# A hybrid decoder step: scale chunks ahead of the u projection, shift added behind it, and convolution states stored from a contiguous block

**Trace summary.** The page is one execution under the profiler, slowest core; times in us unless marked ns, Lnnn a source line. Parts: engine busy times, 40 slices in busy tenths (PEclk is TensorE's granted clock), DMA queues, the critical chain, the costliest instruction groups (busy, mean ns, idle before and its releaser), DMA issues.

```text
span 621.4 us, 8785 instructions
## 1 busy us (share of the span) xinstructions
PE 525.6 (85%) x3452; PEld 313.3 (50%) x3452; DVE 262.0 (42%) x596; ACT 112.8 (18%) x213; POOL 84.6 (14%) x122
## 2 busy tenths in 40 slices
PE   0459999799999989999976999999997768787791
PEld 0448898588888877445553443333332223232240
DVE  5349928896146310565447132322332122101356
ACT  4601180010000153232121111111111001100011
POOL 1000053000011221121111111111111011100002
PEclk9988999999999999999997799999999999989986
DMA  8999024968659759643498499999999999997543
GB/s 278 347 423 281 6 14 95 187 233 323 258 199 51 157 200 401 246 141 119 170 365 373 127 374 419 417 416 417 414 416 418 416 418 414 417 400 283 192 200 143
DMA packets 35961, 173.44 MB, mean 279 GB/s; under 512 B 6860, under 2 KB 9132, under 8 KB 23552
## 3 DMA queue, kind: packets, MB, share of 16 engines
q1 hardware_dynamic: 28032, 153.44, 67.3%
q0 software_dynamic: 7888, 19.43, 10.3%
HBM read 164.13 MB, written 15.41 MB: 289 GB/s over the span
## 4 chain that ended last, share of the span: by engine, by line
PE 56%; SPq 24%; DMA 11%; DVE 5%; issue 2%; ACT 1%; POOL 0%; DVEq 0%; POOLq 0%; ACTq 0%
PE bank L1470 19%; SPq L428 12%; SPq L440 11%; PE bank L1608 9%; DMA arena<-in_w_ada 6%; PE bank L1726 6%; DMA arena<-in_w_exp 4%; PE bank L1755 3%; PE bank L1454 3%; PE bank L1599 3%; PE bank L1656 2%; PE bank L1784 2%; PE bank L1567 1%; PE bank L1561 1%; PE bank L1526 1%
## 5 line engine op out<-in xcount | busy, mean ns | idle before, releaser
L1726 PE MATMUL bank<-arena 128*64 128x512 f32 x512 | 114.3, 594 | 14.8 <-DMA arena<-in_w_exp 13.5
L1470 PE MATMUL bank<-arena 128*128 128x272 f32 x512 | 123.4, 402 | 3.7 <-ACT arena L710 3.7
L1470 PEld LDWEIGHTS bank<-arena 128*128 128x128 f32 x512 | 98.8, 195 | 26.1 <-issue 5.7
L930 DVE TENSOR_TENSOR arena<-arena 128x16 f32<-128x16 f32 (+15 forms) x201 | 95.5, 475 | 22.3 <-ACT arena L795 14.8
L1726 PEld LDWEIGHTS bank<-arena 128*64 128x64 f32 x512 | 40.1, 137 | 86.4 <-issue 83.2
L1755 PE MATMUL bank<-arena 128*64 128x512 f32 x256 | 61.9, 627 | 16.9 <-issue 6.6
L1608 PE MATMUL bank<-arena 128*128 128x512 f32 x128 | 56.7, 596 | 0.0
L1340 DVE TENSOR_TENSOR arena<-arena,bank 128x256 f32<-128x256 f32 x16 | 6.7, 421 | 112.5 <-ACT arena L885 112.5
L1454 PE MATMUL bank<-arena 128*32 128x128 f32 x768 | 26.8, 298 | 31.0 <-DMA arena<-in_w_ada 28.1
L1755 PEld LDWEIGHTS bank<-arena 128*64 128x64 f32 x256 | 19.4, 142 | 49.1 <-issue 39.9
L650 POOL DMA_INDIRECT expert_rows<-arena x16 | 16.2, 1012 | 198.8 <-DVE arena L1356 170.8
(11 more groups left out here) (182 smaller groups left out, 464.5 us busy)
## 6 DMA issues: line engine op xcount, KB each, us to landing
arena<-in_w_exp SPq DMA_DIRECT2D x64, 1024.0 KB, 22.8
arena<-in_w_exp SPq DMA_DIRECT2D x64, 512.0 KB, 19.0
arena<-in_w_ada SPq DMA_DIRECT2D x16, 1024.0 KB, 7.2
arena<-in_w_ada SPq DMA_DIRECT2D x4, 2048.0 KB, 20.1
arena<-in_w_in SPq DMA_DIRECT2D x4, 2048.0 KB, 15.8
arena<-in_w_out SPq DMA_DIRECT2D x2, 2048.0 KB, 13.5
arena<-expert_rows SPq DMA_DIRECT2D x4, 1024.0 KB, 7.8
arena<-in_x_prompt SPq DMA_DIRECT2D x4, 512.0 KB, 7.7
```

The lines of the kernel that those rows point to most:

```text
L930: link(V.tensor_tensor(out, a, b, op))
L1470: ins = mm(bk[:, 0:HTOK], w[:, k, P * f:P * (f + 1)], hT[:, k, HTOK * h:HTOK * (h + 1)], start=(k == 0), stop=(k == KT - 1))
L1726: ins = mm(out[CAP * e:CAP * (e + 1), :], x[:, 4 * h + kk, CAP * e:CAP * (e + 1)], slot[(2 * c + e) % NSLOT][h][:, kk, :], start=(h == 0 a ...
```

**Timings so far.**

- time, median of 3 runs: 620.4 us (620.26 to 622.63)
- profiled execution: 623.31 us, its span 621.4 us
- TensorE matmul / weight load busy: 525.6 us (85%) / 313.3 us (50%)
- VectorE / ScalarE / GpSimd busy: 262.0 us (42%) / 112.8 us (18%) / 84.6 us (14%)
- DMA moved: 173.44 MB in 35961 packets, mean 279 GB/s
- packets under 512 B: 6860

**Reference program.**

```python
mod = jax.nn.silu(c) @ w_ada + b_ada
sh1, sc1, gt1, sh2, sc2, gt2 = jnp.split(mod[:, None, :], N_MOD, axis=-1)
h = _rmsnorm(x, norm1_g) * (1 + sc1) + sh1
z = h @ w_in
gate_b, gate_c, v_in, u = jnp.split(z, [CONV_DIM, 2 * CONV_DIM, 3 * CONV_DIM], axis=-1)
conv_out, new_buf = _short_conv(gate_c * v_in, conv_buf, conv_w)
y_conv = gate_b * conv_out
y_ssm, new_re, new_im = _s5(u, s_re, s_im, ...)
merged = jnp.concatenate([_rmsnorm(y_conv, out_norm_conv_g), _rmsnorm(y_ssm, out_norm_ssm_g)], axis=-1)
x = x + gt1 * (merged @ w_out)
h = _rmsnorm(x, norm2_g) * (1 + sc2) + sh2
x = x + gt2 * _moe(h, ...)        # 32 experts, top 1 group of 4, top 2 of 8
```

**Modification.**

`STREAM` loads the scale chunks 2 and 3 and the u block first, then the shift chunks 0 and 1, then the others. `zu` is computed from tokens that are only scaled. The shift enters as a bias: `shift_products` multiplies the shift rows by the u block (`shiftW`), the result is transposed (`biasT`), and ScalarE (prompt) and VectorE (samples) add it to `u_ph`; VectorE also adds the shift to `hT` before `zc`. Chunks 0 and 1 are computed inside `zu`, chunks 4 and 5 between `zu` and `WT`, and 6 to 11 two at a time inside `zc`, `zv` and `zb` (before: 4 to 11 one per quarter of `zc` and `zv`). The last row of `mod_late` is finished behind the evictions of `zb`, and the expert loads wait until these rows are stored. The convolution states are copied to `end_p` and `end_s` and stored from there; ScalarE's squares no longer wait for these stores. VectorE adds the skip term to `g_sb` ahead of the evictions of `S`. Three spare matmuls (`keep_busy`) stand before `zu`.

```diff
-STREAM = [("ada", 0, None, "b0", None), ("ada", 1, None, "b1", None), ("ada", 2, None, "h0", None), ("ada", 3, None, "late", None),
-          ("in", 0, None, "T", None), ("ada", 4, 0, "h0", ("ada", 2)), ("ada", 4, 1, "h1", ("ada", 2)),
-          ("in", 1, None, "b0", ("ada", 0)), ("in", 2, None, "b1", ("ada", 1)), ("ada", 5, 0, "h2", ("S", (1, 3))),
-          ("ada", 5, 1, "h0", ("ada", 4)), ("ada", 6, 0, "h1", ("ada", 4)), ("ada", 6, 1, "h2", ("ada", 5)),
-          ("ada", 7, 0, "h0", ("ada", 5)), ("ada", 7, 1, "h1", ("ada", 6)), ("ada", 8, 0, "h2", ("ada", 6)),
-          ("in", 3, None, "b0", ("zc", (3, 1))), ("ada", 8, 1, "h0", ("ada", 7)), ("ada", 9, 0, "h1", ("ada", 7)),
-          ("ada", 9, 1, "h2", ("ada", 8)), ("ada", 10, 0, "h0", ("ada", 8)), ("ada", 10, 1, "h1", ("ada", 9)),
-          ("ada", 11, 0, "h2", ("ada", 9)), ("ada", 11, 1, "h0", ("ada", 10)), ("out", 0, None, "b1", ("zv", (3, 1))),
-          ("glu", 0, None, "h0", ("ada", 11)), ("out", 1, None, "b0", ("zb", (3, 1)))]
+STREAM = [("ada", 2, None, "b0", None), ("ada", 3, None, "b1", None), ("in", 0, None, "T", None), ("ada", 0, None, "h0", None),
+          ("ada", 1, None, "late", None), ("in", 1, None, "b0", ("ada", 2)), ("in", 2, None, "b1", ("ada", 3)),
+          ("ada", 4, None, "h0", ("ada", 0)), ("ada", 5, None, "late", ("ada", 1)), ("ada", 6, 0, "h0", ("ada", 4)),
+          ("ada", 6, 1, "h1", ("ada", 4)), ("ada", 7, 0, "h2", ("S", (1, 3))), ("ada", 7, 1, "h0", ("ada", 6)),
+          ("ada", 8, 0, "h1", ("ada", 6)), ("in", 3, None, "b0", ("zc", (3, 1))), ("ada", 8, 1, "h2", ("ada", 7)),
+          ("ada", 9, 0, "h0", ("ada", 7)), ("ada", 9, 1, "h1", ("ada", 8)), ("ada", 10, 0, "h2", ("ada", 8)),
+          ("out", 0, None, "b1", ("zv", (3, 1))), ("ada", 10, 1, "h0", ("ada", 9)), ("ada", 11, 0, "h1", ("ada", 9)),
+          ("ada", 11, 1, "h2", ("ada", 10)), ("glu", 0, None, "h0", ("ada", 10)), ("out", 1, None, "b0", ("zb", (3, 1)))]
...
-    jobs = [("ada", 0, "v")]
+    jobs = []
     for i in range(4):
         jobs += [("xT", (i, 0), "a"), ("xT", (i, 1), "v")]
-    jobs += [("xTs", 0, "v")]
-    jobs += [("ada", c, "v") for c in range(1, 4)] + [("modT", 0, "v")]
-    jobs += [("zu", (f, h), "a") for f in range(FT) for h in range(2)]
+        if i == 1:
+            jobs += [("ada", 2, "v")]
+    jobs += [("xTs", 0, "v"), ("ada", 3, "v"), ("scaleT", 0, "v")]
+    for f in range(FT):
+        jobs += [("zu", (f, 0), "a")] + [("shiftW", 0, "v")] * (f == 3) + [("zu", (f, 1), "a")]
+        jobs += [[("ada", 0, "v")], [("ada", 1, "v")], [("shiftT", 0, "v")], [("biasT", 0, "v")]][f]
+    jobs += [("ada", c, "a") for c in (4, 5)]
     jobs += [("WT", (r, q), "a") for r in range(2) for q in range(4)]
     jobs += [("U1", (f, h), "a") for f in range(FT) for h in range(2)]
     jobs += [("G", (e, q), "a") for q in range(4) for e in range(2)]
     jobs += [("U2", q, "av"[q % 2]) for q in range(8)]
     jobs += [("S", (r, q), "v") for q in range(4) for r in range(2)]
     for f in range(FT):
-        jobs += [("zc", (f, h), "a") for h in range(2)] + [("ada", 4 + f, "a")]
+        jobs += [("zc", (f, h), "a") for h in range(2)] + [("ada", 6 + f // 2, "a")] * (f % 2)
     for f in range(FT):
-        jobs += [("zv", (f, h), "v") for h in range(2)] + [("ada", 8 + f, "a")]
-    jobs += [("zb", (f, h), "v") for f in range(FT) for h in range(2)]
+        jobs += [("zv", (f, h), "v") for h in range(2)] + [("ada", 8 + f // 2, "a")] * (f % 2)
+    for f in range(FT):
+        jobs += [("zb", (f, h), "v") for h in range(2)] + [("ada", 10 + f // 2, "a")] * (f % 2)
...
+        scaleT, shiftT = at(189, KT, 32), at(190, KT, 32)
+        u_bias, u_biasT = at(191, QC), at(191.5, FT, 32)
...
+        end_p = small[:, 32:40].rearrange("p (f k) -> p f k", k=2)
+        end_s = small[:, 40:104].rearrange("p (f b k) -> p f b k", b=NB, k=2)
...
             sp.dma_start(cT, t["cT"]).then_inc(c_loaded, 16)
-            for dst, src in ((lam, t["lam"]), (bc, t["bc"])):
-                sp.dma_start(dst, src).then_inc(par_in, 16)
-            sp.dma_start(fvec, t["fvec"]).then_inc(row_in, 16)
+            sp.dma_start(lam, t["lam"]).then_inc(lam_in, 16)
...
-                if kind == "ada" and c == 0:
+                if kind == "ada" and c == 2:
                     quarters(first_bias, t["b_ada"][:, 0:4 * 512], 4, row_in)
                     quarters(g1_q, t["g1"], 2, row_in)
-                if kind == "in" and c == 1:
+                if kind == "in" and c == 0:
+                    sp.dma_start(bc, t["bc"]).then_inc(par_in, 16)
+                    sp.dma_start(fvec, t["fvec"]).then_inc(fvec_in, 16)
+                if kind == "ada" and c == 7 and part == 0:
                     quarters(late_bias, t["b_ada"][:, 4 * 512:12 * 512], 8, late_row_in)
...
             sp.wait_ge(states_ready, 1)
+            sp.wait_ge(mod_stored, 16 * 4)
...
-            pool.dma_start(t["o_conv_p"], cv_p[:, :, NP_TOK:NP_TOK + 2]).then_inc(state_out, 16)
-            pool.dma_start(t["o_conv_s"], cv_s[:, :, :, NS:NS + 2]).then_inc(state_out, 16)
+            pool.dma_start(t["o_conv_p"], end_p).then_inc(state_out, 16)
+            pool.dma_start(t["o_conv_s"], end_s).then_inc(state_out, 16)
...
-            wait_emptied(act, job("modT"))
+            wait_emptied(act, job("scaleT"))
             for k in range(0, KT, 2):
-                nc.scalar.activation(hT[:, k, 0:NP_TOK], hT[:, k, 0:NP_TOK], ACT.Identity, bias=modT[:, k, 0:1],
-                                     scale=modT[:, KT + k, 0:1]).then_inc(h_act, 1)
+                nc.scalar.activation(hT[:, k, 0:NP_TOK], hT[:, k, 0:NP_TOK], ACT.Copy, scale=scaleT[:, k, 0:1]).then_inc(h_act, 1)
...
+            wait_emptied(act, job("biasT"))
+            for f in range(FT):
+                wait_emptied(act, job("zu", (f, 1)))
+                nc.scalar.activation(u_ph[:, f, :, NB:YC], u_ph[:, f, :, NB:YC], ACT.Identity,
+                                     bias=u_biasT[:, f, 0:1]).then_inc(u_biased[0], 1)
+            ada_late(4)
+            ada_late(5)
...
             act.wait_ge(conv_done, 1)
-            act.wait_ge(state_out, 16 * 3)
             nc.scalar.activation(sqc, y_conv, ACT.Square).then_inc(sqc_ready, 1)
...
+            powers(1)
+            x_turned(0)
+            x_turned(1)
+            dve.wait_ge(row_in, 16 * 8)
+            ada_rows(2)
+            x_turned(2)
+            x_turned(3)
+            ada_rows(3)
+            n = job("scaleT")
             wait_full(dve, n)
-            done(V.tensor_copy(modT, bank(n)[:, :].rearrange("p (m r) -> p m r", r=32)[:, :, 0:ROWS]))
+            done(V.tensor_copy(scaleT, bank(n)[:, 0:KT * 32].rearrange("p (m r) -> p m r", r=32)))
             wait_emptied(dve, job("xT", (3, 0)))
             for k in range(1, KT, 2):
-                V.tensor_scalar(hT[:, k, 0:NP_TOK], hT[:, k, 0:NP_TOK], modT[:, KT + k, 0:1], modT[:, k, 0:1],
-                                ALU.mult, ALU.add).then_inc(h_dve, 1)
+                V.tensor_scalar(hT[:, k, 0:NP_TOK], hT[:, k, 0:NP_TOK], scaleT[:, k, 0:1], None, ALU.mult).then_inc(h_dve, 1)
             n = job("xTs")
             wait_full(dve, n)
             hs = hT[:, :, NP_TOK:TOK].rearrange("p k (b s) -> p k b s", s=NS)
             ps = bank(n)[:, 0:KT * NS_TOK].rearrange("p (k b s) -> p k b s", k=KT, b=NB)
-            done(V.tensor_tensor(hs, ps, modT[:, KT:2 * KT, 1:ROWS].unsqueeze(3).to_broadcast([P, KT, NB, NS]), ALU.mult))
-            tt(hs, hs, modT[:, 0:KT, 1:ROWS].unsqueeze(3).to_broadcast([P, KT, NB, NS]), ALU.add)
+            done(V.tensor_tensor(hs, ps, scaleT[:, :, 1:ROWS].unsqueeze(3).to_broadcast([P, KT, NB, NS]), ALU.mult))
             dve.sem_inc(hs_ready, 1)
+
+            powers(2)
+            powers(4)
+            for r in range(2):
+                link(V.tensor_copy(a4[r], pw[r][:, :, 4]))
             tt(den, lr, lr, ALU.mult)
             tt(x_, li, li, ALU.mult)
             tt(den, den, x_, ALU.add)
...
             cmul([fr, fi], [lr, li], [am1, a[1]], x_, conj=True)
             tt(fr, fr, den, ALU.mult)
             tt(fi, fi, den, ALU.mult)
+            dve.wait_ge(par_in, 16)
             cmul(bb, [bc3(fr, [P, NJ, GH]), bc3(fi, [P, NJ, GH])], b_in, tmp_at(NJ, GH))
-            cmul([w for w in w_p],
-                 [bc3(pw[r][:, :, CH - 1::-1], [P, NJ, CH, GH]) for r in range(2)],
-                 [bb[r].unsqueeze(2).to_broadcast([P, NJ, CH, GH]) for r in range(2)], tmp_at(NJ, CH, GH))
+            ada_rows(0)
...
+            tt(w_p[0], pw_r[0], bb_r[0], ALU.mult)
+            tt(w_t, pw_r[1], bb_r[1], ALU.mult)
+            tt(w_p[0], w_p[0], w_t, ALU.subtract)
+            ada_rows(1)
+            tt(w_p[1], pw_r[0], bb_r[1], ALU.mult)
+            tt(w_t, pw_r[1], bb_r[0], ALU.mult)
+            n = job("shiftT")
+            wait_full(dve, n)
+            done(V.tensor_copy(shiftT, bank(n)[:, 0:KT * 32].rearrange("p (m r) -> p m r", r=32)))
+            tt(w_p[1], w_p[1], w_t, ALU.add)
```

(216 more changed lines are left out.)

8 lines of the change are left out of this document (removed).

**Estimate beforehand.** The prediction took the start to be bound by the load of weights, with TensorE nearly always busy afterwards. Its terms, 12.6 + 5 - 3.8 - 2, gave 12 us less: 608.5 us, range 603 to 614.

**After the run.** The edit saved 2.6% of the run time.

The kernel now takes 604.8 us (median of 4 runs, 601.88 to 605.68) against 620.6 us (median of its 4 runs), a ratio of 0.974 with a 95% interval of 0.970 to 0.978: 15.8 us, or 2.5%, faster.

A forecast was written before the change was run, and what follows sets the result against it.

The forecast's parts named there:

- `zu` starts earlier: Start of the kernel: zu needs only two chunks and the u block, so begins at about 33.5 us, 12.6 us earlier.
- idle time in `zc` and its slow clock gone: Inside zc: chunks asked for long ahead remove the 4.5 us wait and the clock drop after it, giving back about 5 us.
- chunks 0 and 1 now behind the start: TensorE, after zu starts: chunks 0 and 1 move there, adding 2 x 1.9 us.
- shift products and transposes: TensorE: the shift products with two transposes and the hand-overs add about 2 us.
- clock at the start of `zu`: TensorE at the start of zu: the prediction's sum has no clock term there.
- The stores: Small stores of the states: they held DMA engines, not TensorE, so nothing was counted for them.
- The other side: VectorE during zu: new waits could make tables late for the next stage by 15 us, about 623 us; slower given 0.05.
- Everything behind: Stages after the projections: they follow one another, so any shift reaches the end; later modulation rows and gates have slack.

**Why the prediction was right, and where its terms were off.**

The prediction was 608.5 us (603 to 614); the kernel took 604.8 us. Direction and mechanism were right: the projections moved forward as a block, and all later stages with them. Three terms were too small, all on the same side, so the time came out near the lower end of the range.

The main cause of the gain is the earlier start of the u projection: 32.1 us instead of 46.1. It needs only the two scale chunks, which were multiplied, transposed and first applied by about 32 us, and the u block, which now comes third in the queue. With chunks 0 and 1 loaded ahead of the u block again, and nothing else touched, TensorE waited 8.0 us for that block and the kernel took 614.7 us: the order of the loads alone carries 9.9 us of the 15.8, 6.6 of them as a later start of `zu` and the rest as slower matmuls behind the wait. The other 7.4 us of the 14.0 at the start remain in that run (its `zu` starts at 38.7 instead of 46.1). Some 5 of them are an earlier landing of the u block, at 38.7 us instead of 43.9 behind the same four chunks; the rest is the chain from the last chunk that `zu` needs through VectorE and ScalarE, 7.1 us before, which there runs while the block is still loading. What brought the 5 us (0.5 MB of constants gone from the front, or something else in the first loads) no run shows by itself.

Term by term, between the two traces, from the start of the span to the end of `zb` and its chunks:

| step of the prediction | predicted | seen |
|---|---|---|
| `zu` starts earlier | -12.6 | -14.0 |
| idle time in `zc` and its slow clock gone | -5 | -6.4 |
| chunks 0 and 1 now behind the start | +3.8 | +3.8 |
| shift products and transposes | +2 | +2.2 |
| clock at the start of `zu` | not counted | -1.9 |
| sum | -12 | -16.8 with 0.5 of small differences |

- **The start.** The u block was put at 32 us and landed by about 31, and the last chunk's chain of 7 us was put behind 26 us. The second scale chunk was multiplied at 25.4 to 27.4 us. In this kernel the constants stand behind the u block, and ScalarE computes its two sines ahead of the scaling of the tokens instead of in the middle of it; what each of these is worth no run shows. The step held and was 1.4 us too small.
- **The idle time in `zc`.** It was 4.6 us, plus 0.8 and 1.0 us of slower matmuls behind it. The prediction gave the earlier request as the reason why it would go. What held the chunk back was the queue of GpSimd's copies into `T`: from 109.5 to 117 us these had 97% of the DMA engines and the chunk's queue not one packet. With the skip term moved ahead in the kernel before, and the chunks asked for as late as ever, the copies lay earlier, the idle time fell to 0.7 us and the kernel to 615.2 from 619.4 us. In the changed kernel both measures stand: the copies go out at 90.5 us instead of 103.2, and the two halves of the chunk that this stage needs were asked for at 70 to 71 us and took 6.4 and 12.2 us, so they are on chip before the copies begin. The prediction's reason is thus enough there; whether the earlier copies add to it, no run shows.
- **The clock.** The prediction counted no clock term at the start of `zu`. The matmuls of `zu` without the chunks took 32.0 us before, the first of them at a granted clock of 0.50, and 30.2 us in the changed kernel, at 1.00. Without the three spare matmuls the changed kernel took 607.0 us, 2.2 us more. This term was put at nothing without a reason, and it is the largest part of the 4.8 us by which the sum fell short (clock 1.9, start 1.4, idle time 1.4).
- **The stores.** "The small stores of the states held DMA engines, not TensorE, so I count nothing for them" is right about the kernel before: with contiguous stores alone it ran in 1.000 of its time. It was wrong about the change. Chunks 10 and 11 are now requested beside these stores and needed inside `zb`, so that a queue that nobody had waited for would have been waited for: with the direct stores back in the changed kernel TensorE idled 14.3 us for chunk 10 and the kernel took 621.4 us, as long as before (1.003 of it). The copies avoid this loss; they are no gain by themselves. That the prediction did not see it cost nothing only because the change contained the copies.
- **The other side.** The danger named was that VectorE's tables would be late, at 623 us. VectorE did wait, 2.0 us for chunk 1 and 2.7 us for the shift rows, but the table of `G` was ready at 78.84 us and TensorE came to `G` at 78.98 with no idle time. That is a margin of 0.14 us, and it was 0.13 to 0.14 us also where `zu` started 1.2 us earlier (direct stores back) or 6.6 us later (shift chunks first): the last part of the table stands behind the bias products of the shift, so it moves with `zu`. More work on VectorE ahead of it would probably show; no run tried it.
- **Everything behind.** That a shift of the projections reaches the end held: the lead was 16.8 us at the end of `zb`, 15.4 at the router's last transposes (1.3 us were lost in the gate product and the small matmuls ahead of it, at a granted clock of 0.60 and then 0.79 where it had been 0.75 and 0.96), 17.2 at the first expert matmul, and 17.9 at the last expert weights. The modulation rows and gates, now finished behind `zb`, had time to spare: no wait of TensorE or of the expert loads for them appears.

**What to carry to other kernels.**

Ask which operand each stage needs first, and whether the rest of it can be added later as a rank-one term or a bias: here a shift that was added behind the product took 4 MB from the front of the queue. When loads are moved, look at what else uses the DMA engines at their new place: a transfer of small pieces that nobody waits for becomes a stall of 14 us as soon as a load that somebody needs stands beside it. And a part that is worth nothing alone can be what another part needs, so try it inside the change as well as by itself.

**What the runs showed of the hardware.**

- A store of 32 KB in 8 byte pieces took 28.4 to 28.8 us from issue to landing, and two loads of 1 MB issued beside it 31 us each in the mean; the same data from 256 contiguous bytes a partition took 6.6 to 6.9 us, and the loads 10.3 us. The profile puts this time down to the load and not to the store: from 165 to 188 us of the kernel with the direct stores the load's queue is shown with 86% of the engines for 1.05 MB, and the store's with 2%. The Trainium skill, "DMA: Bandwidth & Descriptors", section "Specifications", gives 512 B as the least piece for the full rate; the direction agrees with these numbers. Its section "Queues, rings and completion order" says that each DMA engine takes turns between its queues, a packet at a time; the trace agrees in that last stretch, with 138 packets of the one queue and 85 of the other, and differs beside GpSimd's copies within the on-chip memory: with a load of 1 MB waiting all the time, its queue got no packet for 7.5 us in the kernel before (265 of GpSimd's) and for 8 us in the kernel with the skip term moved ahead (248). Why the turns fail there stays open.
- Three spare matmuls (six instructions in the trace), 2.7 us in all, in the gap ahead of `zu` were worth 2.2 us: without them TensorE was idle for 3.5 us, the granted clock was 0.54 in the stretch of 5 us around the start of `zu`, and the next 32 matmuls took 3.0 us more. After the wait of 8.0 us for the u block it was 0.50, and the same matmuls took as long (10.6 us).
